# The last expert's rows normalized apart from the tiles, and the last down product but one moved ahead

## The diff under test

The loop over matrices ends an expert earlier. The last five products go down(13), down(14), gate(15), up(15), down(15). The tiles are read back when expert 14's adds have landed, into two weight buffers that are free by then, and are normalized and stored without expert 15. Expert 15's rows of y are gathered by index beside that; its down result is added to them on chip, they are normalized by themselves (a row lies in two or four pieces on different lanes, so TensorE averages the pieces' moments with a constant matrix), and they are stored by index over the tiles' rows. Five semaphores of the router are merged into one, which is left out here.

```diff
-MATRICES = [v for e in range(E) for v in ((3 * e, "gate", e), (3 * e + 1, "up", e), (3 * e + 2, "down", e - 1)) if v[2] >= 0]
-MATRICES.append((3 * E, "down", E - 1))
+LAST = E - 1
+MATRICES = [v for e in range(LAST) for v in ((3 * e, "gate", e), (3 * e + 1, "up", e), (3 * e + 2, "down", e - 1)) if v[2] >= 0]
+MATRICES += [(3 * LAST, "down", LAST - 1), (3 * LAST + 1, "gate", LAST), (3 * LAST + 2, "up", LAST), (3 * LAST + 3, "down", LAST)]
...
+        free_1, free_3 = ring[:, SLOT:2 * SLOT], ring[:, 3 * SLOT:4 * SLOT]
+        yt = [free_1[:, D * t:D * t + D] for t in range(ST)] + [free_3[:, 0:D]]
...
 # SyncE, behind the last weight load
+            sp.wait_ge(sem("down_s_mm"), LAST)
+            sp.wait_ge(sem("down_p_mm"), LAST)
+            sp.wait_ge(sem("loaded"), 128)
+            sp.dma_start(pairs, T["const_pairs"]).then_inc(sem("loaded"), 16)
+            for j, name in enumerate(("ln2_g", "ln2_b")):
+                for half in range(2):
+                    sp.dma_start(last_rows_s[64 * half:64 * half + 64, j, :], T[name][:, 512 * half:512 * half + 512].to_broadcast([64, 512])) \
+                        .then_inc(sem("loaded"), 16)
+                for q in range(4):
+                    sp.dma_start(last_rows_p[32 * q:32 * q + 32, j, :], T[name][:, 256 * q:256 * q + 256].to_broadcast([32, 256])) \
+                        .then_inc(sem("loaded"), 16)
             for t in range(NT):
                 if t == 0:
-                    sp.wait_ge(sem("added_s"), 16 * E)
+                    sp.wait_ge(sem("added_s"), 16 * LAST)
                 if t == ST:
-                    sp.wait_ge(sem("added_p"), 64 * E)
-                sp.dma_start(h[:, t, :], y_dram[P * t:P * t + P, :]).then_inc(sem(f"y_back{t}"), 16)
+                    sp.wait_ge(sem("added_p"), 64 * LAST)
+                sp.dma_start(yt[t], y_dram[P * t:P * t + P, :]).then_inc(sem(f"y_back{t}"), 16)
...
 # TensorE
-            for m, kind, e in MATRICES:
+            for m, kind, e in MATRICES[:3 * LAST - 1]:
...
+            down_sample(3 * LAST, LAST - 1)
+            down_prompt(3 * LAST, LAST - 1)
+            gate_sample(3 * LAST + 1, LAST)
+            gate_prompt(3 * LAST + 1, LAST)
+            up_sample(3 * LAST + 2, LAST)
+            up_prompt(3 * LAST + 2, LAST, {5: turn_last_sample})
+            down_sample(3 * LAST + 3, LAST, {6: turn_last_prompt})
+            down_prompt(3 * LAST + 3, LAST)
+            pe.wait_ge(sem("loaded"), 128 + 16 * 13)
+            pe.wait_ge(sem("moments2"), NT + NSPREAD + 1)
+            mm(bank[0][:, 0:2], pairs[:, 0, :], last_mv[0]).then_inc(sem("last_mm"), 1)
+            pe.wait_ge(sem("moments2"), NT + NSPREAD + 2)
+            mm(bank[1][:, 0:2], pairs[:, 1, :], last_mv[1]).then_inc(sem("last_mm"), 1)
+            pe.wait_ge(sem("moments2"), NT + NSPREAD + 3)
+            mm(bank[2][:, 0:2], pairs[:, 1, :], last_e[1]).then_inc(sem("last_mm"), 1)
...
 # ScalarE; scale_tile(t) is the body of the loop over tiles before
-            inner_sample(E - 1)
-            for t in range(NT):
...
+            scale_tile(0)
+            scale_tile(1)
+            inner_sample(LAST)
+            for t in range(2, NT):
+                scale_tile(t)
...
 # GpSimd, behind expert 14's adds
+            pool.wait_ge(sem("gathered"), 16 * E)
+            pool.indirect_dma_start(last_s, None, y_halves,
+                                    bass.IndirectOffsetOnAxis(ap=add_row[:, 0, LAST:E], axis=0)).then_inc(sem("gathered"), 16)
+            for q in range(4):
+                pool.indirect_dma_start(last_p[32 * q:32 * q + CAP_C, :], None, y_quarters,
+                                        bass.IndirectOffsetOnAxis(ap=prompt_add[:, q, LAST:E], axis=0)).then_inc(sem("gathered"), 16)
...
+            pool.wait_ge(sem("y_start"), 16 * (NT + NSPREAD))
+            pool.wait_ge(sem("out_done"), 16 * (2 + NT - NSPREAD))
+            pool.wait_ge(sem("last_y"), 1)
+            pool.indirect_dma_start(out_halves, bass.IndirectOffsetOnAxis(ap=add_row[:, 0, LAST:E], axis=0), last_s, None) \
+                .then_inc(sem("y_start"), 16)
+            pool.wait_ge(sem("last_y"), 2)
+            for q in range(4):
+                pool.indirect_dma_start(out_quarters, bass.IndirectOffsetOnAxis(ap=prompt_out[:, q:q + 1], axis=0),
+                                        last_p[32 * q:32 * q + CAP_C, :], None).then_inc(sem("y_start"), 16)
...
 # VectorE; norm_tile(t) is the body of the loop over tiles before
+            norm_tile(0)
+            norm_tile(1)
+            hidden_sample(LAST)
+            norm_tile(2)
+            hidden_prompt(LAST)
+            norm_tile(3)
+            inner_prompt(LAST)
+            norm_tile(4)
+            dve.wait_ge(sem("gathered"), 16 * (E + 5))
+            dve.wait_ge(sem("loaded"), 128 + 16 * 13)
+            scale_sample(LAST)
+            dve.wait_ge(sem("ys"), E)
+            last_moments(0, last_s, ys)
+            scale_prompt(LAST)
+            dve.wait_ge(sem("ysc"), E)
+            last_moments(1, last_p, ysc)
+            last_squares(0)
+            last_squares(1)
+            last_affine(0, last_s, last_rows_s)
+            last_affine(1, last_p, last_rows_p)
```

More of the change, by code:

```diff
@@ L174, in constants @@
     token = np.arange(SEQ_S).reshape(ST, P)
-    return {"const_ck": ck, "const_feats": feats, "const_dft_f": dft_f, "const_dft_i": dft_i,
+    pairs = np.stack([(i[:, None] % n == i[None, :] % n) * (n / P) for n in (64, 32)], 1)
+    return {"const_pairs": pairs.astype(np.float32), "const_ck": ck, "const_feats": feats, "const_dft_f": dft_f, "const_dft_i": dft_i,
             "pos_row": rows[token // GRID_W].transpose(1, 0, 2), "pos_col": cols[np.arange(P) % GRID_W]}
@@ L373, in build @@
         ln2row = reg(0, 2048).rearrange("p (j d) -> p j d", j=2)
+        free_1, free_3 = ring[:, SLOT:2 * SLOT], ring[:, 3 * SLOT:4 * SLOT]
+        yt = [free_1[:, D * t:D * t + D] for t in range(ST)] + [free_3[:, 0:D]]
+        last_s, last_p = free_3[:, 1024:1536], free_3[:, 1536:1792]
+        last_rows_s = free_3[:, 1792:2816].rearrange("p (j d) -> p j d", j=2)
+        last_rows_p = free_3[:, 2816:3328].rearrange("p (j d) -> p j d", j=2)
+        pairs = free_3[:, 3328:3584].rearrange("p (w c) -> p w c", w=2)
+        last_bn, last_mv, last_mean, last_e, last_root = (
+            [free_3[:, 3584 + 16 * i + 6 * w:3584 + 16 * i + 6 * w + n] for w in range(2)] for i, n in enumerate((6, 2, 2, 2, 1)))
+        prompt_out = misc[0:CAP_C, 704:708].bitcast(U32)
+        out_halves = O[1].rearrange("t (j d) -> (t j) d", j=2)
+        out_quarters = O[0].rearrange("t (j d) -> (t j) d", j=4)
         u_dram = nc.dram_tensor("u_dram", [TOK, D], F32, kind="Internal").ap()
-        y_dram = nc.dram_tensor("y_dram", [TOK + CAP_C, D], F32, kind="Internal").ap()
+        y_dram = nc.dram_tensor("y_dram", [TOK, D], F32, kind="Internal").ap()
         h_spill = nc.dram_tensor("h_spill", [P, NT * D], F32, kind="Internal").ap()
@@ L454, in load @@
                         if s >= 4:
-                            sp.wait_ge(sem("router_mm"), 1)
+                            sp.wait_ge(sem("route"), ROUTE["router_mm"])
                         if m == 1:
@@ L987, in _ @@
                         i = mm(bank[bank_][32 * j:32 * j + 32, 0:n], wr[:, 2 * j + k, :], u2T[:, 2 * j + k, a:a + n], k, 2)
-            i.then_inc(sem("router_mm"), 1)
+            i.then_inc(sem("route"), 1)
             pe.wait_ge(sem("logit_row"), 2)
@@ L998, in _ @@
             pe.wait_ge(sem("top_list"), 1)
-            pe.transpose(bank[7][:, 0:3 * E], top_list, ident[0:3 * E, 0:3 * E]).then_inc(sem("list_tr"), 1)
+            pe.transpose(bank[7][:, 0:3 * E], top_list, ident[0:3 * E, 0:3 * E]).then_inc(sem("route"), 1)
             pe.wait_ge(sem("top_list"), 2)
             mm(bank[5][0:E, 0:P], list_T[:, E:2 * E], C("flip"))
-            mm(bank[5][0:E, P:2 * P], list_T[:, 2 * E:3 * E], ident).then_inc(sem("list_tr"), 1)
+            mm(bank[5][0:E, P:2 * P], list_T[:, 2 * E:3 * E], ident).then_inc(sem("route"), 1)
             pe.wait_ge(sem("token_row"), 1)
-            pe.transpose(bank[7][0:CAP, 0:E], top_token, ident[0:E, 0:E]).then_inc(sem("token_tr"), 1)
+            pe.transpose(bank[7][0:CAP, 0:E], top_token, ident[0:E, 0:E]).then_inc(sem("route"), 1)
             pe.wait_ge(sem("lane_row"), 1)
@@ L1010, in _ @@
                 i = pe.transpose(bank[5][0:CAP_C, E * (5 + q):E * (6 + q)], lane_rows[:, 1, 32 * q:32 * q + CAP_C], ident[0:E, 0:E])
-            i.then_inc(sem("lane_tr"), 1)
+            i.then_inc(sem("route"), 1)
             pe.wait_ge(sem("mod_row"), 12)
@@ L1017, in _ @@
                 i = pe.transpose(bank[3 + k // 4][:, CAP * (k % 4):CAP * (k % 4) + CAP], xg[0:CAP, P * k:P * k + P], ident[0:CAP, 0:CAP])
-            i.then_inc(sem("xT_mm"), 1)
-            pe.wait_ge(sem("lane_rows"), 3)
+            i.then_inc(sem("route"), 1)
+            pe.wait_ge(sem("lane_rows"), 4)
             pe.wait_ge(sem("g2row"), 2)
```

(149 more changed lines are left out.)

4 lines of the change are left out of this document (2 added, 2 removed).

## What the kernel has to compute

```python
def expert_choice_ffn(u, w_router, w_gate, w_up, w_down):
    bsz, l, _ = u.shape
    cap = EC_FACTOR * l // N_EXPERTS
    probs = jax.nn.softmax((u @ w_router).astype(jnp.float32), axis=-1)
    aff, idx = lax.top_k(jnp.swapaxes(probs, 1, 2), cap)
    bidx = jnp.arange(bsz)[:, None, None]
    xs = u[bidx, idx]
    hid = jax.nn.silu(jnp.einsum('becd,edf->becf', xs, w_gate)) * jnp.einsum('becd,edf->becf', xs, w_up)
    ys = jnp.einsum('becf,efd->becd', hid, w_down) * aff[..., None].astype(u.dtype)
    return jnp.zeros_like(u).at[bidx, idx].add(ys)

# the end of trunk_layer
    x = layer_norm(ALPHA * x + g2 * expert_choice_ffn(u, w_router, w_e_gate, w_e_up, w_e_down), ln2_g, ln2_b)
```

## The kernel as it stood

| | |
|---|---|
| measured time, three runs | 1425.85 us median (1421.66 to 1427.12) |
| span of the profiled execution (the profile gives no other time of its own for it) | 1418.4 us |
| TensorE matmul busy | 1339.8 us, 94% |
| VectorE busy | 589.7 us, 42% |
| HBM traffic | 300.76 MB, mean 212 GB/s |

### One profiled run, no edit

The page is one execution under the profiler, slowest core; times in us unless marked ns, Lnnn a source line. Parts: engine busy times, 40 slices in busy tenths (PEclk is TensorE's granted clock), DMA queues, the critical chain, the costliest instruction groups (busy, mean ns, idle before and its releaser), DMA issues.

```text
span 1418.4 us, 23847 instructions
## 1 busy us (share of the span) xinstructions
PE 1339.8 (94%) x10548; PEld 744.3 (52%) x10548; DVE 589.7 (42%) x1292; ACT 232.9 (16%) x476; POOL 135.6 (10%) x113
## 2 busy tenths in 40 slices
PE   6999999999999999999999977999999999999992
PEld 2455554657888875665764432444444444434440
DVE  6223236636677653543423675222323222222205
ACT  4311213134432332110100031000000000000001
POOL 0000000000000000000000010113222222223132
PEclk9999999999999999999999997999999999999996
DMA  9831203211000001410153169999999999999976
GB/s 387 365 119 66 104 35 152 71 61 64 2 3 3 2 17 74 188 65 0 60 177 149 45 249 352 399 402 396 400 400 404 402 383 402 402 400 400 420 302 163
DMA packets 32289, 300.76 MB, mean 212 GB/s; under 512 B 4251, under 2 KB 7451, under 8 KB 15676
## 3 DMA queue, kind: packets, MB, share of 16 engines
q1 hardware_dynamic: 21308, 272.51, 47.8%
q0 software_dynamic: 7760, 17.31, 5.0%
q10 hardware_dynamic: 3120, 9.44, 1.7%
HBM read 282.98 MB, written 17.83 MB: 212 GB/s over the span
## 4 chain that ended last, share of the span: by engine, by line
PE 60%; DMA 6%; DVE 4%; issue 1%; ACT 0%; SPq 0%; DVEq 0%
PE bank L652 59%; DMA ring<-w_e_down_dram 3%; DMA front<-w_e_down_dram 2%; PE bank L1076 1%; DVE front L1776 0%; DVE stats L2183 0%; DMA y_dram<-front,misc 0%; DMA front<-u_dram,misc 0%; DVE misc L2049 0%; DVE hbuf L2189 0%; DMA hbuf<-y_dram 0%; PE bank L586 0%; DVE misc L2047 0%; DVE front L2050 0%; PE bank L1078 0%
## 5 line engine op out<-in xcount | busy, mean ns | idle before, releaser
L652 PE MATMUL bank<-front,ring 128*128 128x128 f32 (+3 forms) x1416 | 401.8, 443 | 3.0 <-ACT misc L1113 1.2
L652 PE MATMUL bank<-ring,front 128*32 128x256 f32 (+3 forms) x2640 | 350.9, 458 | 4.8 <-DVE front L2103 2.3
L652 PEld LDWEIGHTS bank<-front,ring 128*128 128x128 f32 (+1 forms) x1416 | 223.8, 190 | 180.9 <-issue 160.6
L652 PE MATMUL bank<-front 128*32 128x256 f32 (+4 forms) x3152 | 294.7, 356 | 7.4 <-DVE front L1776 5.2
L652 PEld LDWEIGHTS bank<-ring,front 128*32 128x32 f32 (+3 forms) x2640 | 152.3, 126 | 197.0 <-issue 161.5
L652 PEld LDWEIGHTS bank<-front 128*32 128x32 f32 (+3 forms) x3152 | 174.0, 137 | 116.1 <-issue 79.9
L652 PE MATMUL bank<-hbuf,front 128*32 128x256 f32 (+3 forms) x736 | 109.7, 434 | 0.0
L1430 POOL DMA_INDIRECT y_dram<-front,misc x64 | 82.7, 1292 | 150.8 <-DVE front L2152 136.2
L2115 DVE STREAM_TRANSPOSE front<-front 32x256 f32<-32x256 f32 x180 | 78.2, 434 | 14.5 <-DMA front<-u_dram,misc 9.3
L652 PEld LDWEIGHTS bank<-hbuf,front 128*32 128x32 f32 (+2 forms) x736 | 58.1, 142 | 47.8 <-issue 31.5
L1404 POOL DMA_DIRECT2D u_dram<-front x5 | 2.9, 571 | 834.1 <-DVE front L1984 834.1
(11 more groups left out here) (304 smaller groups left out, 959.6 us busy)
## 6 DMA issues: line engine op xcount, KB each, us to landing
ring<-w_e_down_dram SPq DMA_DIRECT2D x18, 2048.0 KB, 26.1
ring<-w_e_gate_dram SPq DMA_DIRECT2D x16, 2048.0 KB, 25.6
ring<-w_e_up_dram SPq DMA_DIRECT2D x16, 2048.0 KB, 23.9
front<-w_e_gate_dram SPq DMA_DIRECT2D x12, 2048.0 KB, 25.8
front<-w_e_up_dram SPq DMA_DIRECT2D x12, 2048.0 KB, 26.0
ring<-w_in_dram SPq DMA_DIRECT2D x11, 2048.0 KB, 7.8
front<-w_e_down_dram SPq DMA_DIRECT2D x11, 2048.0 KB, 27.9
ring<-w_mod_dram SPq DMA_DIRECT2D x10, 2048.0 KB, 12.4
```

The costliest lines, as they stand in the source:

```text
L652: return pe.matmul(out, lhsT, rhs, start=(k == 0), stop=(k == n - 1))
```

## Expected

TensorE sets the pace in the last three matrices, then VectorE's tail: tiles done near 1399, last rows 7 us, stores 10, end near 1416, 2 us less than before. Forecast 1424 us, range 1413 to 1433.

## On the chip

The edit cost 0.8% of the run time.

The changed kernel takes 1436.84 us (median of 4, 1436.18 to 1438.38), the kernel before 1426.10 us beside it: ratio 1.008, 95% interval 1.0067 to 1.0093. It is slower by 10.7 us, outside the range of the forecast.

The account below looks back on a forecast made before the run.

Parts of the forecast that it names:

- some 3 us to land: After VectorE's last rows: five stores by index cost about 7 us to issue, then some 3 us to land, 10 together.
- The sum: End of the span: VectorE done near 1399, last rows some 7 us more, stores 10, end near 1416, 2 us less.
- the size of the delay: Tile reads to last rows: first tile at 1381, five tiles at 3.35 us each, VectorE done with them near 1399.
- The queue in front of the read: Tile reads stand behind the last weight matrix, issued at 1346.25, median landing 29.2 us, and thirteen small loads.
- The gain of some 14 us: End of the span: about 14 us sooner if the tiles were really finished earlier, which was not expected.
- The stall: TensorE before the last hidden product: ready near 1387, wanted near 1377, because tiles 0 and 1 go first; about 9 us.
- The rival on the slower side: Last down product starts at half clock after the stall, tiles 5 us later: about 1434 us; slower by over 0.5%, chance 0.25.

## Afterwards

### Why the prediction was wrong

The forecast was 1424 us, no change, with 1413 to 1433 as its range. The kernel took 1436.84 us against 1426.10 us.

**The main cause.** The change makes GpSimd the last engine with work to do, and in these kernels the span ends no sooner than 9.2 to 9.6 us after GpSimd's last DMA is issued or its last wait is over. Before, GpSimd's last store was issued by 1409.08, 5.7 us ahead of VectorE's last result (1414.83), so that this tail lay beneath two tiles' work, and the span ended 3.5 us after VectorE. After, five stores by index follow VectorE's last result (1419.19): 5.6 us until the last is issued (1424.75), then 9.6 us in which no engine and no DMA is busy, to 1434.37. That is 15.2 us in place of 3.5, 11.7 more. VectorE's own last result doesn't come sooner, though the tiles were moved ahead: counted from the last weight load it comes 0.8 us earlier than before (67.7 in place of 68.6), counted from the load before that one at the same time (79.1 in both). So the tail, 11.7 us more, makes up the measured 10.7 to within 1 us. Shown by taking away: without the five stores (the output then lacks expert 15's part) the time fell to 1424.99 us (1.0005 of before); when GpSimd's program ended earlier still, to 1421.11 us (0.9976). Shown by adding to the kernel before: one small late DMA from GpSimd cost 5.7 us, and a mere wait of GpSimd for the last tile 4.1 us. The late tiles are the other half of the story: with the tiles read early from another array, and the tail as it is, the kernel took 1426.26 us, level with before (1.0011).

The Trainium skill, Runtime: NRT & Kernel Launch, section "The ~15µs preamble/postamble breakdown", lists a barrier behind the kernel that waits until all engines are done. What the trace shows is such a barrier inside the span, at the end of the kernel's own program: ScalarE was through at 1426.2 and its last semaphore event came at 1434.3, 0.2 us after GpSimd's drain, the closing instruction of its program, had ended.

**The step that failed first: "some 3 us to land".** The sum gave the stores by index 10 us behind VectorE's last result, 7 to issue and 3 to land. The issue was sized well enough (5.6 us), and the last store did land 2.0 us after the start of its issue. But the landing isn't the end: 9.6 us follow the issue, and the term measured 15.2 us. The trace of before had the sign of it, a span ending 9.3 us after GpSimd's last DMA, but ScalarE's last store landed at 1417.49, so near to that end that it seemed to explain it.

**The second: the size of the delay.** The sum had the first tile at 1381, VectorE through the tiles near 1399 and the last rows ready near 1406. With 5.2 us taken off, by which the profile of after already lags when the last weight load is issued, the first tile landed at 1385.2, VectorE was through the tiles at 1406.5, and the last rows were ready at 1414.0. So the sum's end, 1416 against 1429.2, was 13.2 us too early: 4.2 us by the first tile, 3.3 us between the first tile and the last, 0.5 us by the last rows, and 5.2 us by the stores. Between the tiles the sum had 18 us in all; the five tiles alone took 17.8, the hidden products and their copy 1.5, and waits for TensorE 1.9.

The queue in front of the read was named rightly and sized too small: the second half of the last weights landed 33.9 us after its issue (31.5 us before), the last of the thirteen small loads 4.0 us behind it, the first tile 0.75 us behind that. A wait that the prediction didn't see held back the issue of the read until 1379.55: expert 14's rows had to wait for expert 13's adds to land, because the two down products now follow each other directly, and the add of its own sample rows took 12.89 us under the weight stream, where the last such add of the kernel before took 5.0 us. Which of the two set the landing no run separates; the landings one behind the other speak for the queue.

On that queue the Trainium skill, DMA: Bandwidth & Descriptors, section "Queues, rings and completion order", says that each DMA engine takes the descriptors of a queue in their order. The trace fits this, without showing single engines: the second half of the last weights landed at 1385.71, the last of the small loads at 1389.70, the first tile at 1390.45.

**What was right.** The gain of some 14 us for tiles finished earlier was not expected to come, because the tiles would be late, and they are; with the tiles read early from an array that nobody adds to the kernel took 10.6 us less. The stall was foretold at 9 us and measured 14.65 us, with TensorE at 1.2 GHz for the 5.5 us behind it.

**The rival on the slower side came near by luck.** It had the stall, the half clock behind it and tiles 5 us later than counted make the kernel take about 1434 us. The tiles were later, by 4 us. But with the last hidden products put ahead of the tiles the stall and the half clock were gone, TensorE ran the last down product at 2.4 GHz, and the time fell by only 3.2 us: VectorE's chain over the tiles started at 1390.3, as in the changed kernel, and the tail behind it was the same. The 9.6 us of that tail, without which the kernel would not be slower than before, stand in no part of the rival.

### What to carry to other kernels

Ask of every engine when its program ends, not only when its last result is there: in these kernels GpSimd had to be through some 9 us ahead of the others to cost nothing. Its last work then belongs in front of the last work of VectorE, and a plain last store on ScalarE's queue, where it landed 2.6 us after its issue; a last store by index from another engine than GpSimd was not tried. When work is moved forward in time, follow its inputs through the queues of that earlier stage; here an add and a read that took 5 and 4 us in the quiet end took 13 and 11 us beside the weight stream and behind the small loads. A long stall of the busiest engine is not yet a loss of the same length: another engine's chain may run beneath it, and a kernel without the stall tells.

### What the runs showed that was not expected

GpSimd's end takes about 9 us, and no row of the profile's page shows it. From the end of its program (its last DMA issued, or its last wait over) to the end of the span it took:

| kernel | GpSimd's program ends | span ends | between |
|---|---|---|---|
| before | 1409.08 | 1418.36 | 9.3 us |
| after | 1424.75 | 1434.37 | 9.6 us |
| after, hidden products first | 1421.35 | 1430.97 | 9.6 us |
| after, tiles early | 1414.83 | 1424.46 | 9.6 us |
| after, no stores by index | 1414.26 | 1423.67 | 9.4 us |
| before, one late DMA | 1420.16 | 1429.46 | 9.3 us |
| before, only a late wait | 1420.16 | 1429.37 | 9.2 us |

In these seven it hardly depends on the kind or number of late DMAs. In the eighth, without the stores and with GpSimd's program ending at 1404.71, the drain ended at 1413.79, 9.1 us later, and lay beneath VectorE's work. What GpSimd does in it stays open. The figures also mean that the kernel before itself ended on GpSimd's tail, by 0.4 us: the drain ended at 1418.12, the last output had landed at 1417.49 and ScalarE was done at 1417.74.
